# Both backward scans rebuilt, mixer weights loaded a stage early, x read between the modulation weights (two-layer hybrid block, 8 cores)

**Trace summary.** The page is one execution under the profiler, slowest core; times in us unless marked ns, Lnnn a source line. Parts: engine busy times, 40 slices in busy tenths (PEclk is TensorE's granted clock), DMA queues, the critical chain, the costliest instruction groups (busy, mean ns, idle before and its releaser), DMA issues.

```text
span 2870.1 us, 44383 instructions; the slowest of 8 cores (2842.8 to 2870.1 us)
## 1 busy us (share of the span) xinstructions
PE 2307.2 (80%) x15253; PEld 1248.5 (44%) x15432; DVE 1719.6 (60%) x3024; ACT 1228.1 (43%) x2408; POOL 594.4 (21%) x606
## 2 busy tenths in 40 slices
PE   2487666886678979999997966677657897999998
PEld 2364443433345435555543644443324443444444
DVE  1624764568665286666668457655867527666665
ACT  1434665667475131111124456674756713111112
POOL 1312121057530040000003122102746003000000
PEclk9798997876789999999998989888669998999999
DMA  9781003000123054444303210030012123221203
GB/s 187 217 113 16 1 1 51 1 1 1 24 45 122 22 84 79 74 66 76 51 15 121 34 16 1 3 50 1 1 24 45 34 86 59 45 45 30 44 16 118
DMA packets 103493, 144.88 MB, mean 50 GB/s; under 512 B 8296, under 2 KB 73192, under 8 KB 103280
## 3 DMA queue, kind: packets, MB, share of 16 engines
q0 software_dynamic: 76752, 85.18, 19.6%
q1 hardware_dynamic: 26528, 56.86, 5.8%
HBM read 199.94 MB, written 27.26 MB: 79 GB/s over the span
## 4 chain that ended last, share of the span: by engine, by line
PE 50%; DVE 16%; issue 11%; ACT 11%; DMA 6%; POOL 5%; POOLq 0%; DVEq 0%; ACTq 0%; SPq 0%
PE ps L984 15%; PE ps L952 15%; PE ps L917 6%; ACT W_PTa L1715 4%; DMA Y_wm<-w_mod 2%; PE ps L759 2%; PE ps L443 2%; POOL X_C L1787 1%; DVE Wz_syb L1215 1%; PE ps L405 1%; DVE Y_ntmp L1041 1%; PE ps L742 1%; DMA W_wx<-w_in 1%; DVE Wz_su L1286 1%; ACT X_mh L1584 1%
## 5 line engine op out<-in xcount | busy, mean ns | idle before, releaser
L952 PE MATMUL ps<-H_hT,Y_wu 128*128 128x512 bf16 (+1 forms) x2258 | 483.6, 370 | 16.0 <-POOL H_hT L1917 7.9
L984 PE MATMUL ps<-Y_hid,Y_wd 128*128 128x512 bf16 (+1 forms) x2258 | 480.8, 368 | 15.7 <-DVE X_xT L1410 11.7
L1740 ACT ACTIVATE Y_rl<-ps 128x512 f32<-128x512 f32 (+1 forms) x288 | 162.4, 573 | 685.3 <-PE ps L952 675.0
L1410 DVE SCALAR_TENSOR_TENSOR X_xT<-ps,C_modp,X_xT 128x512 f32<-128x512 f32 (+1 forms) x576 | 402.0, 718 | 43.4 <-PE ps L984 5.6
L1386 DVE TENSOR_TENSOR Y_hid<-Y_rl 128x512 bf16<-128x512 f32 (+1 forms) x288 | 195.5, 685 | 278.6 <-ACT Y_rl L1740 278.5
L952 PEld LDWEIGHTS ps<-H_hT,Y_wu 128*128 128x128 bf16 x2304 | 227.0, 99 | 262.7 <-issue 19.2
L984 PEld LDWEIGHTS ps<-Y_hid,Y_wd 128*128 128x128 bf16 x2304 | 224.6, 98 | 259.8 <-issue 19.2
L917 PE MATMUL ps<-Y_yT,H_wo 128*128 128x512 bf16 (+1 forms) x850 | 179.9, 372 | 3.3 <-DVEq L385 2.5
L1463 ACT ACTIVATE W_nsq<-X_xT 128x4096 bf16<-128x4096 f32 (+1 forms) x19 | 63.5, 3344 | 204.2 <-PE ps L405 126.1
L1715 ACT ACTIVATE W_PTa<-ps 128x1024 bf16<-128x1024 f32 x160 | 147.9, 1065 | 3.0 <-PE ps L891 2.7
L1927 POOL DMA_DIRECT2D Y_wu<-w_up x16 | 14.2, 889 | 605.4 <-PE ps L917 353.2
(11 more groups left out here) (268 smaller groups left out, 4172.1 us busy)
## 6 DMA issues: line engine op xcount, KB each, us to landing
xs_scratch<-X_xT SPq DMA_DIRECT2D x8, 2048.0 KB, 12.3
X_xT<-xs_scratch SPq DMA_DIRECT2D x8, 2048.0 KB, 19.9
Y_wu<-w_up POOLq DMA_DIRECT2D x16, 1024.0 KB, 10.6
Y_wd<-w_down POOLq DMA_DIRECT2D x16, 1024.0 KB, 12.8
Y_wm<-w_mod POOLq DMA_DIRECT2D x12, 1024.0 KB, 16.8
W_wm<-w_mod POOLq DMA_DIRECT2D x12, 1024.0 KB, 8.1
Y_xin<-x SPq DMA_DIRECT2D x16, 512.0 KB, 9.0
W_mw<-w_in POOLq DMA_DIRECT2D x8, 1024.0 KB, 11.2
```

The costliest lines, as they stand in the source:

```text
L952: mm = pe.matmul(ps[fc][:, 0:n], lhsT=wu[sl % 2][:, k, fc * 128:(fc + 1) * 128], rhs=hT[:, k, s0:s0 + n], start=k == 0, stop=k == 7)
L984: mm = pe.matmul(ps[4 + c % 4][:, 0:n], lhsT=wd[sl % 2][:, fc, c * 128:(c + 1) * 128], rhs=hid[step % 2][:, fc, 0:n], start=fc == 0, stop= ...
L1410: dve.scalar_tensor_tensor(out=xT[:, c, s0:s0 + n], in0=ps[4 + c % 4][:, 0:n], scalar=modp[l][:, 40 + c, j:j + 1], in1=xT[:, c, s0:s0 + n] ...
L1740: act.activation(out=rl[fc][:, 0:n], in_=ps[fc][:, 0:n], func=AF.Relu)._wait_ge(*at("f_up", l, step, fc)).then_inc(*sig("f_rl", l, step, fc))
```

**Old kernel.**

| | us |
|---|---|
| median of 3 runs (2874.1 to 2992.3) | 2877.0 |
| the profiled execution, its own time | 2872.1 |
| its span, slowest core (8 cores: 2842.8 to 2870.1) | 2870.1 |
| TensorE / VectorE / ScalarE / GpSimd busy | 2307.2 / 1719.6 / 1228.1 / 594.4 |
| mean granted TensorE clock of the cores | 0.901 to 0.908 |

**Computes.**

```
mod = split(silu(c) @ w_mod[l] + b_mod[l], 6)                 # shift, scale, gate twice
u   = modulate(rms_norm(x, g1), mod[0], mod[1]) @ w_in[l]     # (2304, 4128)
mLSTM (4 heads x 128), forward and backward in time:
    C = decay*C + k'^T v ;  h = (S*D) v + g*(q C), divided by max(|den|, .)
    out = rms_norm(h_fwd + h_bwd) * norm_g * sigmoid(o)
SSD (8 heads x 64, state 64, 2 groups), forward and backward:
    xBC = silu(conv3(xBC)); H = decay*H + B^T (w x) ; y = (C B^T * D) x + e*(C H)
    out = rms_norm((y_fwd + y_bwd + d_skip*x) * silu(z)) * norm_g
windowed attention (8 q heads, 2 kv heads x 64) with context keys and sink
x += mod[2] * (concat(mLSTM, SSD, att) @ w_out)
x += mod[5] * (relu(modulate(rms_norm(x, g2), mod[3], mod[4]) @ w_up)^2 @ w_down)
```

**Patch.**

- First stage: x blocks are transposed first; the four modulation slices are multiplied after blocks 3, 5, 7 and 9; four more `xin` buffers lie on the slices' places once these are used; the norm runs one tile behind instead of two. The gate and k weights (`pool_before`) are requested after tile 1's norm.
- The eight remaining modulation slices of layer 0 leave the gates stage and go into the mLSTM forward loop (after blocks 3, 5, ... 17).
- mLSTM backward: gate times gain and times h run on GpSimd (`pool_m_u`), `mh` is doubled, the gain is in the gate, so `yT` is written by one copy; the orders on TensorE, VectorE and ScalarE are new, numerator 1 of step s is made in step s+1 (`pe_m_back`), the block's transpose two steps later.
- SSD backward: weighted x on GpSimd (`pool_s_xw`); d_skip*x by TensorE as two diagonal matmuls per head (high and low half of d); the state's decay and addition in one VectorE operation per head, in both directions; new orders.
- `wx` is requested in the mLSTM's backward loop at block 6, `wa` in the SSD's at block 4, both in dead parts of area X.
- SyncE stands at no barrier but the one ahead of the reload of `xT`.

```diff
 def pe_first(pe):
-    for fg in range(4):
-        ...
-        pe_mod(pe, 0, fg, wm[fg], ps[6 + fg % 2])
     for idx in range(5):
         for tb in blocks_of(idx):
             ...
+            if tb in MOD_AFTER:            # (3, 5, 7, 9)
+                fg = MOD_AFTER.index(tb)
+                pe.wait_ge(*at(f"ld_wm0{fg}", fg))
+                if fg >= 2:
+                    pe.wait_ge(*at("mod_add", 0, fg - 2))
+                pe_mod(pe, 0, fg, wm[fg], ps[6 + fg % 2])
 def vector(dve):
...
+            if idx == 2:
+                dve_mod_end(dve, 0, g12, 0)
+                dve.wait_ge(*at("mod_g", 0, 0))
+                dve_norm_t(dve, 0, 1, 0)
             if idx >= 2:
-                dve_norm_t(dve, 0, 1, idx - 2)
+                dve_norm_t(dve, 0, 1, idx - 1)
 def pe_gates(pe, l):
-            if l == 0 and u % 2 == 1 and u < 16:
-                ...
 def pe_mlstm(pe, l):      # forward loop over c
+            if l == 0 and c % 2 == 1 and c > 1:
+                fg = 4 + (c - 3) // 2
+                pe.wait_ge(*at(f"ld_wm0{fg % 2}", fg))
+                pe_mod(pe, 0, fg, wm[fg % 2], ps[3][:, 8 * (fg - 4):8 * (fg - 3)])
...
         for s in range(ns):
+            if s > 0:
+                pe_m_dC(pe, l, 1, n - 1, rev[n - 1], mkw[(NB - 1 + n - 1) % 2])
+                pe_m_back(pe, l, s - 1)
+            if s > 0:
+                pe.wait_ge(*at("m_dt", l, s - 1, 1))
+            ...
+            pe_m_L(pe, l, s, 0, c)
+            if s >= 1:
+                pe.wait_ge(*at("m_qw", l, min(s + 1, ns - 1), 1))
+            if s >= 2:
+                pe_m_tr(pe, l, s - 2)
+            if s >= 1 and n < NB - 1:
+                pe.wait_ge(*at("m_th", l, s - 1))
+                pe_m_KT(pe, l, 1, n, c)
...
+def pool_m_u(pool, l, s):
+    pool.tensor_tensor(out=mth[s % 2][:], in0=mth[s % 2][:], in1=rv(RV_MLG, 512), op=ALU.mult)...
+    pool.wait_ge(*at("m_ug", l, s))
+    pool.tensor_tensor(out=mth[s % 2][:], in0=mth[s % 2][:], in1=mh[s % 2][:], op=ALU.mult)...
 def dve_m_end(dve, l, s):
-    dve.tensor_tensor(out=msq[:], in0=mth[s % 2][:], in1=mh[:], op=ALU.mult)...
 def act_m_y(act, l, s):
-    for h in range(4):
-        ...
-        y = act.activation(out=yT[:, h, ...], in_=pb[1][...], func=AF.Copy, scale=convp[:, 24 + h:25 + h])
+    act.copy(out=yT[:, 0:4, c * 128:(c + 1) * 128], in_=pb[1][:, 0:512]...)
 def dve_s_H(dve, l, d, n, c):
-    dve.tensor_tensor(out=H32[d][:], in0=H32[d][:], in1=ps[6][:, 0:256], op=ALU.add)...
+    for h in range(4):
+        st = dve.scalar_tensor_tensor(out=H32[d][:, h * 64:(h + 1) * 64], in0=H32[d][...], scalar=decS[:, c, d, h:h + 1], in1=ps[6][...], op0=ALU.mult, op1=ALU.add)
 def pe_ssd(pe, l):        # backward loop, per head hh
-                    mm = pe.matmul(ps[3][...], lhsT=sPT[g][...], rhs=xtok[...], start=True, stop=True)
+                    pe.matmul(ps[3][...], lhsT=sPT[g][...], rhs=x_, start=True, stop=False)
+                    pe.matmul(ps[3][...], lhsT=dgh[:, hh, :], rhs=x_, start=False, stop=False)
+                    mm = pe.matmul(ps[3][...], lhsT=low, rhs=x_, start=False, stop=True)
 def pool_ssd(pool, l):
-    pool.dma_start(out=wx[:], ...)
-            pool.tensor_tensor(out=sxd[:]..., in0=xtok[:, c, :]..., in1=rv(RV_DSK, 8)..., op=ALU.mult)
-            pool.tensor_tensor(out=su[0][:], in0=su[0][:], in1=sxd[:], op=ALU.add)
-                pool_s_hd(pool, l, 1, n + 1, rev[n + 1])
+                    pool_s_xw(pool, l, n, rev[n])
+            if rev[n] == 4:
+                pool.wait_ge(*at("s_yz", l, s - 2))
+                pool.dma_start(out=wa[:], ...)
 def pool_mlstm(pool, l):
+            if l == 0 and n % 2 == 1 and 3 <= n < 15:      # forward loop
+                pool_mod(pool, 6 + (n - 3) // 2)
+            if rev[n] == 6:                                # backward loop
+                pool.wait_ge(*at("m_N", l, s, 0))
+                pool.dma_start(out=wx[:], ...)
```

More of the change, by code:

```diff
@@ L299, in build @@
     vaug = RX.take("vaug", [128, NB, 4, 130], BF16)
-    C0s = RX.take("C0s", [128, NB - 1, 4, 130], BF16)
     C32 = [RX.take(f"C32{i}", [128, 4, 130], F32) for i in range(2)]
-    mh = RX.take("mh", [128, 512], F32)
+    mh = [RX.take(f"mh{i}", [128, 512], F32) for i in range(2)]
     msq = RX.take("msq", [128, 512], F32)
@@ L348, in build @@
     aA = [RX.take(f"aA{i}", [128, 640], F32) for i in range(2)]
+    aqr = [RX.take(f"aqr{i}", [128, 704], BF16) for i in range(2)]
+    assert RX.cur <= gate_mark + 6144
+    RX.cur = gate_mark + 6144
+    wa = RX.take("wa", [128, 8, 768], BF16)
+    qk = RX.take("qk", [128, 6, NT], BF16)
     aB = [RX.take(f"aB{i}", [128, 640], F32) for i in range(2)]
     akr = [RX.take(f"akr{i}", [128, 128], F32) for i in range(2)]
-    aqr = [RX.take(f"aqr{i}", [128, 704], BF16) for i in range(2)]
     ars = [RX.take(f"ars{i}", [128, 10], F32) for i in range(3)]
@@ L385, in meet @@
         e.drain().then_inc(*sig("meet_" + me, stage))
-        for other in ENGINES:
+        for other in COMPUTE:
             if other != me:
@@ L803, in pe_ssd @@
             for g in range(2):
+                if g == 1 and s > 0:
+                    pe_s_out(pe, l, s - 1)
                 pe.wait_ge(*at("s_PT", l, s, g))
@@ L1167, in dve_mlstm @@
             c = rev[n]
+            if s > 0 and n < NB - 1:
+                dve_m_kw(dve, l, 1, n, c, mkw[(NB - 1 + n) % 2])
             if s > 0:
@@ L1420, in vector @@
         dve.wait_ge(*at("ld_bm0"))
-        for fg in range(4):
-            dve_mod_add(dve, 0, fg, ps[6 + fg % 2], bm)
-        dve_mod_end(dve, 0, g12, 0)
-        dve.wait_ge(*at("mod_g", 0, 0))
         for idx in range(5):
@@ L1564, in act_mlstm @@
             if g < ns:
-                for d in range(2):
-                    act_m_wr(act, l, g, d)
+                act_m_wr(act, l, g, 1)
             if s > 0:
@@ L1892, in gpsimd @@
             if l == 0:
-                for fg in range(6, 12):
-                    pool.wait_ge(*at("mod_mm", 0, fg - 2))
-                    pool.dma_start(out=wm[fg % 2][:], in_=wmod_v[0][:, :, fg * 512:(fg + 1) * 512]).then_inc(*dma(f"ld_wm0{fg % 2}", fg))
+                pool_mod(pool, 4)
+                pool_mod(pool, 5)
             meet(pool, "pool", ("gates", l))
@@ L1904, in gpsimd, with pool_mod @@
         meet(pool, "pool", "mlp")
+    def pool_mod(pool, fg):
+        if fg >= 6:
+            pool.wait_ge(*at("mod_mm", 0, fg - 2))
+        else:
+            pool.wait_ge(*at("x_tr", NB - 1, 1))
+        pool.dma_start(out=wm[fg % 2][:], in_=wmod_v[0][:, :, fg * 512:(fg + 1) * 512]).then_inc(*dma(f"ld_wm0{fg % 2}", fg))
     def pool_before(pool, l):
```

367 lines of the change are left out of this document (181 added, 186 removed).

**Estimate beforehand.** The prediction took the mLSTM backward loop as bound by engines' waiting order, the SSD loop by VectorE, stage starts by weight loads. Terms summed to -151 from 2872.1, plus 4.9 for the median: 2726 us, range 2670 to 2795.

**Outcome.** The edit saved 5.8% of the run time.

The changed kernel takes 2707.65 us (median of 4 runs, 2705.59 to 2710.64), the kernel before 2875.55 on the same chip (median of 4, 2869.06 to 2992.3): a ratio of 0.9424, 95% interval 0.9404 to 0.9444. Forecast: 2726 in a range of 2670 to 2795. The profiled span fell from 2870.1 to 2704.0 us, by 166.1; the forecast had 151. The eight spans lie between 2688.8 and 2704.0, the mean granted clock of the cores between 0.930 and 0.939.

A forecast was written before the change was run, and what follows sets the result against it.

The forecast's parts named there:

- First stage, -18: First stage: ends at 114 us against 131.6, with one tile's norm left after the last squares; 18 us less.
- a block of 0.52 MB takes 2.2 us, so the slice lands between 44 and 57; I take 54: First stage: the fourth modulation slice shares DMA with six more x blocks and lands at 54 us.
- rival D: DMA: the first stage gains nothing and layer 0's mLSTM forward loop loses 20 us; 2756 us, chance 0.06.
- Gates -23 and forward loop +8: Layer 0: eight slice products leave the gates, 23 us less; their loads delay the mLSTM forward loop, 8 us more.
- mLSTM backward, -64: mLSTM backward loops: steps fall from 10.99 and 10.78 to 9.0 us by fewer handover waits; 64 us less.
- Rival A: mLSTM backward loop closes over another wait and its step stays at 10.9 us; 2790 us, chance 0.11.
- rival C: GpSimd's lock makes VectorE wait 0.7 us in each of the 34 mLSTM steps; 2750 us, chance 0.06.
- SSD backward, -15: SSD backward loops: VectorE's load falls to 6.1 us, the step to 7.0; 15 us less.
- rival B: SSD loop becomes TensorE's at 1.2 GHz, 8.3 us per step; 2770 us, chance 0.11.
- VectorE loses weighted x (0.85, rows 6): SSD backward loop: moving weighted x off VectorE takes 0.85 us from its load per step.
- Weights early, -16 and -23: Conv and attention starts: weights requested earlier no longer delay them; 16 us less at conv, 23 at attention, both layers together.
- Rival E: TensorE stays at 1.2 GHz through both backward loops, making the kernel slower; 2939 us, chance 0.03.

The follow-up runs named there:

- Experiment 1: The changed kernel with blocks 10 to 17 of x requested only once the fourth modulation slice has landed; 2691.6 us, 0.9376 of the kernel before.
- Experiments 4 and 5: Gate times h back on VectorE in the changed kernel, 2711.8 us (0.944); the same product alone moved to GpSimd in the kernel before, 1.0012.
- experiment 7: The changed kernel with VectorE's old order, scaling the previous block's output before the divide of direction 0; 2743.0 us, 0.9547 of the kernel before.
- experiment 6: The kernel before with h double-buffered and VectorE dividing direction 0 before finishing the previous block's output in the mLSTM backward loop; 1.0281 of the kernel before.
- experiment 3: The changed kernel without the 16 diagonal matmuls per SSD step, d_skip*x left out of the output; 0.9426 of the kernel before.
- experiment 9: The changed kernel with wx and wa requested at the start of their stages, as before; 2748.0 us, 0.9558 of the kernel before.

**Why the prediction was right, and where a step failed.**

- *First stage, -18: failed.* The step "a block of 0.52 MB takes 2.2 us, so the slice lands between 44 and 57; I take 54" counted only blocks 4 to 9, which the slice product stands behind in TensorE's order. The transfers that compete are those that SyncE has issued: with eight buffers all 18 blocks are asked for by 56.8, and behind them two tables and the first stores of x from 58.4. The slice came at 69. From the slice on the layout was right: 59 to 60 us forecast, 62 measured. Experiment 1 gives both: held back, the slice lands at 52 and the stage gains 18. It is the first half of rival D. That the forecast of the whole still came within 19 us is luck as far as this step goes: its miss of 18 was outweighed by loops that gained more than their terms.
- *Gates -23 and forward loop +8*: 21.8 and 12.3, the second inside its bounds (2 to 20), for the reason given: ahead of four of the eight products TensorE waits for the slice, 4.9, 2.9, 1.3 and 0.9 us. The stretch moved 114 GB/s with a DMA share of 0.81.
- *mLSTM backward, -64*: right in mechanism, mis-sized in one term. The floor of 7.0 stands (TensorE busy 7.0 of 8.29); "0.4 more for the steps at 1.2 GHz" is zero, as PEclk is 1.00, and the handovers are 1.3, not 1.6. Step 8.3 against 9.0. Experiments 4 and 5 put the gain in the orders, not in the moved load (0.25 of 2.6). VectorE's order is worth 0.86 (experiment 7), and only with the rest of the rebuild (experiment 6). The other 1.5, of the orders on TensorE and ScalarE together, no run takes apart. The 1.47 that the prediction read for four passes of `yT` is a sum of durations that overlap. Rival A is out, rival C too: `m_out` takes 0.682 in the median.
- *SSD backward, -15*: 22.1 came, the step 6.7 against 7.0. Four scalar_tensor_tensor passes take 0.84 together, against 0.9. TensorE was no bound (experiment 3, rival B out). The step missed the sign of one part: "VectorE loses weighted x (0.85, rows 6)" is no gain, because the pass on GpSimd costs VectorE 1.19 in y2 and yz. The contention that the prediction laid on the mLSTM as rival C sat here.
- *Weights early, -16 and -23*: 16.3 and 24.9 by stage, 41 together; 40 by experiment 9. The load's own wait was the price, with what was late next (the table copies, the rope tables) as said.
- *Rival E* did not come in the changed kernel. Experiment 6 shows a milder form of it: 1.2 GHz in a part of almost every step, and a step of 13.65.

**What to carry to other kernels.**

When loads compete for DMA, count what the issuing queue can have in flight by its buffers, not what the consumer reads ahead of the wait; holding back what nobody needs yet was worth 14 us here, two lines of code. A pass moved to GpSimd beside a VectorE loop with two-operand SBUF passes can cost more than it saves; look at the longest and shortest duration of one form of VectorE's before moving it. A loop that no engine fills is bought open by orders on several engines at once: one of them alone can make a wait longer and, by way of TensorE's clock, cost nearly what the rebuild of the loop gains (79 us against 88).

**What the runs showed of the hardware.**

- The same mLSTM work on TensorE ran at 2.4 GHz throughout in the changed kernel (PEclk 1.00), with a fall to 1.2 GHz in every third to fifth step of the kernel before (0.91), and with one in almost every step, behind an idle stretch of 2.5 us, in experiment 6 (0.76).
- In the SSD loop, from 580 to 640 us, PEclk was 0.92 with 16 more matmuls of 64 columns per step and 0.67 without them; the step was 6.72 both ways.
- Of two queues in one stretch of 17 us, SyncE's moved 4.30 MB and GpSimd's casting loads 0.64 MB.
- Four ScalarE copies of 128 columns, 0.28 each, take 0.75 back to back where one of 512 takes 0.57.
